# Last dilated head: softmax statistics exchanged by TensorE products instead of through memory

## The diff under test

In the last head alone, the four transfers are gone. A constant of 0/1 matrices and masks (128 x 1032 float32) is loaded once. VectorE spreads each softmax's four maxima and four sums over four masked groups of eight columns (`d_part`), TensorE multiplies them by the four matrices of the direction and sums them in a bank of PSUM (`d_swap`), and VectorE copies the eight columns back (`d_take`). The two `d_swap` are issued within projection block 8, ahead of its chunks 2 and 5. The layer norm's order on the engines is unchanged.

```diff
@@ -210,6 +210,8 @@
                 dST = sb("dST", [P, TILES * P], F32, dil)
                 btab = sb("btab", [P, JOINED, 2 * 256], F32, dil)
                 dstat = sb("dstat", [P, 64], F32, dil)
+                exchange = sb("exchange", [P, 8 * P + 8], F32, dil)
+                parted = sb("parted", [P, 2, NT, 8], F32, dil)
                 c_sum = sb("c_sum", [P, S], F32, dil)
                 c_sq_sum = sb("c_sq_sum", [P, S], F32, dil)
             ctanh = dq[0][:, :]
@@ -301,6 +303,7 @@
             "l_mean", "l_centred", "l_sq", "l_var", "l_rms", "l_normed", "l_tanh", "l_gated", "l_hi", "l_lo"))
         d_scores, d_maxed, d_normed, d_turned, d_out, d_pv = (sem(x) for x in ("d_scores", "d_maxed", "d_normed", "d_turned", "d_out", "d_pv"))
         d_exped, d_stored, d_came, d_diff, d_weights, d_factor = (sem(x) for x in ("d_exped", "d_stored", "d_came", "d_diff", "d_weights", "d_factor"))
+        in_exchange, d_parted, d_swapped = sem("in_exchange"), sem("d_parted"), sem("d_swapped")
         c_summed, c_sq_summed = sem("c_summed"), sem("c_sq_summed")
         d_vturned, d_v, d_hi, d_lo = sem("d_vturned"), sem("d_v"), sem("d_hi"), sem("d_lo")
         m_tanh, m_mixed, m_hi, m_lo = sem("m_tanh"), sem("m_mixed"), sem("m_hi"), sem("m_lo")
@@ -595,6 +598,8 @@
 
             pool.wait_ge(rms_ready, 4)
             for g in range(GROUPS):
+                if g == 0:
+                    pool.dma_start(exchange[:], t["c_exchange"]).then_inc(in_exchange, 16)
                 pool.dma_start(btab[:, :, BAND_AT[g]:BAND_AT[g] + BAND[g]], bias_ap(g)).then_inc(in_btab, 16)
             def sum_chunk(c):
 
@@ -1031,16 +1036,19 @@
                             d_result(h - 1)
                     if b == 4:
                         d_exp(h, 0)
-                        d_store(h, 0)
-                    if b == 6:
+                        if h < JOINED - 1:
+                            d_store(h, 0)
+                    if b == 6 and h < JOINED - 1:
                         d_load(h, 1)
                     if b == 7:
                         d_exp(h, 1)
-                        d_store(h, 1)
+                        if h < JOINED - 1:
+                            d_store(h, 1)
                         d_vtok(h, 0)
-                        if h == JOINED - 1:
+                        if h < JOINED - 1:
+                            d_load(h, 0)
+                        else:
                             layer_norm(7)
-                        d_load(h, 0)
 
             def mix_tanh(i, b):
 
@@ -1557,9 +1565,28 @@
                 own.settle()
                 ts(d_neg[:, 4 * lay:4 * lay + 4], dstat[:, 16 * lay:16 * lay + 4], -1.0, None, ALU.mult).then_inc(d_maxed, 1)
 
+            def d_part(h, lay):
+
+                dve.wait_ge(d_exped, 2 * h + lay + 1)
+                dve.wait_ge(in_exchange, 16)
+                mask = exchange[:, 8 * P + 4 * lay:8 * P + 4 * lay + 4].unsqueeze(1).broadcast_to([P, NT, NT])
+                for v in range(2):
+                    at = 16 * lay + 4 * v
+                    ins = tt(parted[:, lay, :, 4 * v:4 * v + 4], dstat[:, at:at + 4].unsqueeze(2).broadcast_to([P, NT, NT]), mask, ALU.mult)
+                ins.then_inc(d_parted, 1)
+
+            def d_take(lay):
+                dve.wait_ge(d_swapped, lay + 1)
+                own.mark(dve.tensor_copy(dstat[:, 16 * (1 - lay) + 8:16 * (1 - lay) + 16], A[2][:, 16 * lay:16 * lay + 8]))
+
             def d_diffs(h):
 
-                dve.wait_ge(d_came, 32 * (h + 1))
+                if h < JOINED - 1:
+                    dve.wait_ge(d_came, 32 * (h + 1))
+                else:
+                    d_take(0)
+                    d_take(1)
+                    own.settle()
                 m, top = d_m, d_top.rearrange("p (a c) -> p a c", a=2)
                 own.mark(tt(top, m[:, :, 0, :], m[:, :, 1, :], ALU.max))
                 own.settle()
@@ -1626,6 +1653,8 @@
                         tt(order_of(dvT[:, ::-1]), src, scale, ALU.mult).then_inc(evac, 1)
                     if b in (3, 6):
                         d_soft(h, b // 6)
+                    if h == last and b == 6:
+                        d_part(h, 0)
                     if b == 8:
                         d_diffs(h)
                     if b == 8 and h == last:
@@ -1639,6 +1668,8 @@
                         taps(KC * CONV)
                     else:
                         layer_norm(b)
+                    if h == last and b == 7:
+                        d_part(h, 1)
                     if b == 8 and h < last:
                         d_weigh(h)
                     if h < last:
@@ -2218,9 +2249,20 @@
                 ins.then_inc(d_vturned, 1)
 
 
+            def d_swap(lay):
+
+                pe.wait_ge(d_parted, lay + 1)
+                if lay == 0:
+                    pe.wait_ge(d_out, 4 * (JOINED - 1))
+                for j in range(NT):
+                    ins = mm(A[2][:, 16 * lay:16 * lay + 8], exchange[:, (4 * lay + j) * P:(4 * lay + j + 1) * P], parted[:, lay, j, :],
+                             start=(j == 0), stop=(j == NT - 1))
+                ins.then_inc(d_swapped, 1)
+
             for h in range(JOINED):
                 for b in range(9):
-                    products("dil", 0, 9 * h + b, 9 * h + b, H)
+                    swaps = h == JOINED - 1 and b == 8
+                    products("dil", 0, 9 * h + b, 9 * h + b, H, each=(lambda c: d_swap((c - 2) // 3) if c in (2, 5) else None) if swaps else None)
                     if h:
                         if b == 0:
                             d_values(h - 1, 2)
@@ -2406,6 +2448,15 @@
     out = {"c_ident": np.eye(P, dtype=f)}
     out["c_mask"] = np.where(np.arange(P)[None, :] <= np.arange(P)[:, None], 0.0, NEG).astype(f)
 
+    place = np.arange(P)
+    swap = np.zeros((P, 8 * P + 8), f)
+    for j in range(NT):
+        swap[:, j * P:(j + 1) * P] = (place[None, :] // 32 == j) & (place[:, None] // NT == place[None, :] % 32)
+        swap[:, (4 + j) * P:(5 + j) * P] = (place[None, :] % NT == j) & (place[:, None] % 32 == place[None, :] // NT)
+        swap[:, 8 * P + j] = place % NT == j
+        swap[:, 8 * P + 4 + j] = place // 32 == j
+    out["c_exchange"] = swap
+
     half = DK // 2
     inv = (1.0 / (f(10000.0) ** (np.arange(half, dtype=f) / f(half)))).astype(f)
     ang = inv[:, None] * np.arange(S, dtype=f)[None, :]
```

## The program it belongs to

```python
s = jnp.where(valid[None, None, :, None], s + bias, NEG_INF)
m = jnp.max(s, axis=-1)
p = jnp.exp(s - m[..., None])
l = jnp.sum(p, axis=-1)
o = jnp.einsum("brnhqk,brnkhd->brnqhd", p, vv.astype(jnp.float32))
...
o = o / l[..., None]
...
w = l * jnp.exp(m - jnp.max(m, axis=0, keepdims=True))
return jnp.sum(w[..., None] * o, axis=0) / jnp.sum(w, axis=0)[..., None]
```

## The kernel as it stood

| | us |
|---|---|
| median of 3 runs | 1871.74 (1870.78 to 1872.85) |
| profiled execution, own time | 1870.47 |
| its span in the trace | 1867.4 |
| PE busy | 1838.4 (98%) |
| PEld busy | 1499.9 (80%) |
| DVE busy | 833.7 (45%) |
| ACT busy | 728.6 (39%) |
| POOL busy | 787.1 (42%) |
| mean granted TensorE clock | 0.995 |

### Its profile

One profiled execution on the slowest core, in us unless ns is written; L12 is line 12 of the kernel. 1 busy time (PEld: TensorE's weight loads), 2 busy tenths in 40 slices (PEclk: granted clock), 3 DMA queues, 4 the chain that ended last, 5 costly groups with the idle time before them and its releaser, 6 DMA issues.

```text
span 1867.4 us, 23593 instructions
## 1 busy us (share of the span) xinstructions
PE 1838.4 (98%) x8424; PEld 1499.9 (80%) x8424; DVE 833.7 (45%) x1481; ACT 728.6 (39%) x1147; POOL 787.1 (42%) x376
## 2 busy tenths in 40 slices
PE   8999999999999999999999999997999899999998
PEld 6887777888888777788888888886888678888887
DVE  5024334343110454443249989956333464455202
ACT  5333333333333454443342233247233374444313
POOL 3443344444444333344444543443444454444442
PEclk9999999999999999999999999999999999999999
DMA  5333332333333323232333444331333323333332
GB/s 169 109 85 86 90 90 79 92 95 90 91 99 104 101 74 96 79 99 83 100 90 101 106 88 91 80 77 47 92 101 101 90 75 92 93 101 91 112 96 96
DMA packets 293549, 174.20 MB, mean 93 GB/s; under 512 B 16368, under 2 KB 280072, under 8 KB 293472
## 3 DMA queue, kind: packets, MB, share of 16 engines
q1 hardware_dynamic: 280528, 165.17, 30.9%
q0 software_dynamic: 2448, 7.93, 1.6%
q10 hardware_dynamic: 10496, 0.07, 0.3%
HBM read 170.95 MB, written 2.20 MB: 93 GB/s over the span
## 4 chain that ended last, share of the span: by engine, by line
PE 94%; ACT 2%; DVE 2%; DMA 1%; issue 0%; POOL 0%; SPq 0%; DVEq 0%; ACTq 0%; POOLq 0%
PE proj L1832 23%; PE proj L1834 23%; PE proj L1833 22%; PE A L1919 1%; PE PV L1952 1%; PE A L2076 1%; PE A L2078 1%; PE A L2077 1%; PE A L2358 1%; PE A L2356 1%; PE A L2357 1%; PE PV L1956 1%; PE A L1925 1%; PE A L1935 1%; DMA wraw<-w_in 1%; PE A L2015 1%
## 5 line engine op out<-in xcount | busy, mean ns | idle before, releaser
L525 POOL TENSOR_TENSOR wlo<-wraw,whi 128x1024 fp32r<-128x1024 f32 (+1 forms) x305 | 724.0, 2377 | 1007.5 <-ACT whi L659 1007.3
L659 ACT ACTIVATE whi<-wraw 128x1024 fp32r<-128x1024 f32 (+1 forms) x304 | 318.8, 1049 | 759.6 <-DMA wraw<-w_in 169.5
L1832 PE MATMUL proj<-Hh,whi 128*128 128x512 f32 x1448 | 584.8, 404 | 0.2 <-POOL wlo L525 0.2
L1834 PE MATMUL proj<-Hh,wlo 128*128 128x512 f32 x1448 | 566.4, 391 | 0.0
L1833 PE MATMUL proj<-Hl,whi 128*128 128x512 f32 x1448 | 565.9, 391 | 0.0
L1832 PEld LDWEIGHTS proj<-Hh,whi 128*128 128x128 f32 x1448 | 273.1, 189 | 62.4 <-issue 5.2
L1833 PEld LDWEIGHTS proj<-Hl,whi 128*128 128x128 f32 x1448 | 273.2, 189 | 60.9 <-issue 6.5
L1834 PEld LDWEIGHTS proj<-Hh,wlo 128*128 128x128 f32 x1448 | 272.8, 188 | 58.2
L1515 DVE SCALAR_TENSOR_TENSOR A<-cin,dwT,A 128x512 f32<-128x512 f32 x232 | 175.1, 755 | 6.8
L1832 PE MATMUL proj<-Oh,whi 128*128 128x512 f32 x256 | 101.0, 394 | 0.0
L1834 PE MATMUL proj<-Oh,wlo 128*128 128x512 f32 x256 | 99.7, 389 | 0.0
(11 more groups left out here) (437 smaller groups left out, 2747.2 us busy)
## 6 DMA issues: line engine op xcount, KB each, us to landing
wraw<-w_in SPq DMA_DIRECT2D x68, 512.0 KB, 3.8
wraw<-fox_w_in SPq DMA_DIRECT2D x57, 512.0 KB, 3.6
wraw<-ret_w_in SPq DMA_DIRECT2D x44, 512.0 KB, 3.7
wraw<-w_up SPq DMA_DIRECT2D x44, 512.0 KB, 3.7
wraw<-w_out SPq DMA_DIRECT2D x40, 512.0 KB, 4.0
wraw<-w_down SPq DMA_DIRECT2D x22, 512.0 KB, 3.5
wraw<-w_mem_kv SPq DMA_DIRECT2D x16, 512.0 KB, 4.0
wraw<-conv_pw_w SPq DMA_DIRECT2D x8, 512.0 KB, 3.9
```

What stands on the lines that cost most here:

```text
L525: pool.tensor_tensor(wlo[s][:, 0:r, :], wraw[s][:, 0:r, :], whi[s][:, 0:r, :].bitcast(F32), ALU.subtract).then_inc(w_lo, 1)
L659: f(whi[s][:, 0:r, :], wraw[s][:, 0:r, :], ACT.Copy).then_inc(w_hi, 1)
L1832: mm(dst, whi[s][:, c, :], xh, start=(first and c == 0), stop=False)
L1834: ins = mm(dst, wlo[s][:, c, :], xh, start=False, stop=(last and c == chunks - 1))
```

## Timing with the edit

The kernel needs nearly the same time, 0.19% less.

The changed kernel takes 1867.23 us (median of 20 runs, 1865.2 to 1870.64), the kernel before 1870.94 us on the same chips (20 runs, 1867.15 to 1874.83). The ratio is 0.9981, with a 95% interval of 0.9975 to 0.9987: about 3.6 us faster (1870.94 x 0.0019), between 2.4 and 4.7 us.

The account below looks back on a forecast made before the run. The ScalarE and DVE chain through both softmaxes was taken to set PE's Cl wait, with PE full from there; the comparison's delay less about 1.7 us was netted to 0.5 to 2.5, taken as 1.5 us later: 1873.2 us, range 1871.0 to 1876.5.

Parts of the forecast that it names:

- When the second softmax's sums are ready: Last head: sums ready only at about 1274.7 us, as in the kernel before; two issues gone bring the values' copy 0.8 us earlier.
- PE stands some 6.5 us inside block 8: Last head, ahead of chunk 5: PE waits some 6.5 us for the second softmax's sums, which the second exchange product needs.
- The nine matmuls behind the stand: Rest of block 8: nine matmuls that took 2.2 us ahead of the gap now follow it, some 4 us at half clock.
- The comparison some 2.4 us later: DVE's exchange work waits for block 8, so the maxima are compared near 1282.5 instead of 1280.07 us.
- The slow pair of DVE operations gives back 1.7 us: Two small DVE operations, 1.94 us beside a GpSimd pass, no longer fall beside one: about 1.7 us comes back.
- From PE's wait for Cl on: End of the dilated stage: the Cl wait comes 0.5 to 2.5 us later, and from there PE is full to the end.
- The sum: Net of all terms at the Cl wait: between 0.5 and 2.5 us later, taken as 1.5 us.

## Review

### Why the prediction was wrong

The main cause of the measured gain is a store of 4 KB that the change drops, that of the first softmax's maxima and sums. In the last head it left ScalarE's queue 0.5 us ahead of a weight load, in 1040 packets, 1024 of them its 4-byte pieces. It landed after 10.8 us, and the 512 KB of weights behind it after 13.1 us instead of 3.8. ScalarE works in order and stood 13.6 us for those weights instead of 4.1; that delay ran through its layer norm into the second softmax's exponential, the statistics, the normalizing and the last operand of the third mix product. With this one store put back into the changed kernel, read by nobody, the ratio to the kernel before went from 0.9981 to 1.0012; with the store written in rows of 32 bytes and the exchange left in memory, the kernel before became 6.7 us faster (0.9964).

Times below that are "from the start" count from the turning of values behind block 7, the last block but one of the head, which all kernels have. The comparison is VectorE's of the two softmaxes' maxima, and the normalizing is ScalarE's scaling of the probabilities behind it.

Point by point:

- **When the second softmax's sums are ready (the step that failed).** The prediction took the time of the sums, 1274.7 us, over from the kernel before, and let the removed transfers give 0.8 us of issue time. It priced a transfer by its issue on ScalarE (0.37 us) and by the wait for the last one (1.85 us), and never by what it does to other transfers. From the start the second exponential came 5.8 us earlier (2.54 us instead of 8.37). The wait itself was to be read in the timeline before: ScalarE idle for 13.61 us, ended by a weight load, right behind the store.
- **PE stands some 6.5 us inside block 8, the head's last, for the second exchange product.** It stood 2.70 us, as the sums came early. In the kernel with the store put back it stood 5.84 us: the reasoning held for a kernel that still has the late weights.
- **The nine matmuls behind the stand, some 4 us at the lower clock.** From the end of the stand at 1273.45 us to the end of the block at 1277.66 it took 4.21 us, near the forecast, but partly by luck: the small exchange products, which the forecast did not count, took 0.92 us of it. The nine matmuls took 3.29 us, because the first three still ran at a granted clock of 1.00 (0.23 to 0.24 us apart) and only the other six at the lower one (0.51 in this stretch, 0.43 us apart).
- **The comparison some 2.4 us later.** It came 1.45 us earlier from the start (14.31 against 15.76 us). With the store put back it came 3.2 us later (18.96 against 15.76 us), so with the store's effect left as it was, the sign was right and the size not far off. That the product inside the block costs was also right: with the second product issued behind the block the comparison came 5.2 us earlier than in the changed kernel (9.07 us from the start), and the ratio went from 0.9981 to 0.9955.
- **The slow pair of DVE operations gives back 1.7 us.** It did, 1.94 us became 0.24, but not by the pair coming later: the pair kept its place (1281.12 and 1280.80 us), and it was the GpSimd pass that ran earlier, from 1275.64 to 1278.01 us instead of 1280.58 to 1282.96. The size was right, the reason luck. GPSIMD Engine Reference of the Trainium skill, section Specifications, says that GpSimd shares its SBUF interfaces with VectorE and contends with VectorE instructions that have two SBUF inputs. The pair is of that kind, and the traces agree: 1.94 and 1.96 us beside a GpSimd pass of 2.4 us, 0.24 us without one. Whether the pair meets a pass depends on when both run and not on how the statistics are exchanged: the slow pair came back in both faster kernels, the one with the row store (1.94 us) and the one with the product behind the block (1.96 us).
- **From PE's wait for Cl on, the low part of the convolution branch's values, PE is full to the end.** What matters of it held: the wait stayed 2.0 us with the change (it was 1.0 us in the kernel with the row store), the start of the normalizing to the read of the third mix product took 21.4 us in all five kernels (21.38 to 21.40), and what ends the chain ahead of that wait sets the time. It is not full in the strict sense, as PE still waits 1.4 us for VectorE's Al and 4.9 us for its Hl, both with and without the change.
- **The sum.** 1.5 us slower was forecast, about 3.6 us faster was measured. The terms written out give 0.7 us (2.4 less 1.7); 1.5 was the middle of a range of 0.5 to 2.5 that was not worked out. The forecast is close to the kernel with the store put back, 2.2 us slower by its ratio (interval 0.6 to 3.9), so what it missed is the effect of the store, 5.8 us by the two ratios.

What makes a 4-byte write so costly is not settled by these runs. DMA: Bandwidth & Descriptors of the Trainium skill, section Specifications, states that below 512 bytes the transfer engines do a read-modify-write. The traces agree that small packets are far off the line rate (4 KB in 10.8 us by 4 bytes, 512 KB in 3.8 us); whether that mechanism is what blocks the neighbours, they don't show. Lying below that bound does not decide it alone: the pieces of 32 bytes landed in 1.4 us ahead of a weight load, and a store in pieces of 16 bytes in 1.6 us with no weight load beside it. The size of the pieces, their number and how they are scattered in memory changed together, and no run separates them.

### What to carry to other kernels

A transfer's price is not its issue and its own wait alone: compare the landing of whatever was issued on any queue just behind it with the median of its kind, and put a scattered transposition on the load rather than on the store where a weight stream runs beside it. Where a late wait ends a chain on an in-order engine, follow that engine back to its last long idle time before trusting its times for the changed kernel. And before a product that waits for late data is put inside a block of others, count what of the block then stands behind it: issued behind the block it held PE 0.23 us instead of 2.70.

### What the runs showed of the hardware that was not expected

- 1024 writes of 4 bytes to memory from one issue (1040 packets) held a 512 KB load issued 0.5 us later to 13.1 us from issue to landing, against 3.8 us without them (12.9 us with the store put back into the changed kernel, 3.7 us with 144 packets instead). In the records the small packets take 1.4% of the engines' time in a window of 34 us, so the busy share of their own queue does not show the cost; the landing times do.
- It is no event of one place: the first head still has this store in all five kernels, where it landed in 11.1 to 12.7 us and the three weight loads around it in 8.9 to 10.9 us (medians). What it costs there was not tested.
- Reads of 4 bytes did far less: the last load of the kernel before, also 4 KB in pieces of 4 bytes, landed in 2.2 us with no weight load beside it. In the kernel with the row store a weight load issued between two gathering loads landed in 5.1 us, against 4.2 us for its counterpart in the kernel before.
